# A hybrid decoder layer: table sets of ScalarE asked for by name, and half of an output operand made earlier

**Trace summary.** The page is one execution under the profiler, slowest core; times in us unless marked ns, Lnnn a source line. Parts: engine busy times, 40 slices in busy tenths (PEclk is TensorE's granted clock), DMA queues, the critical chain, the costliest instruction groups (busy, mean ns, idle before and its releaser), DMA issues.

```text
span 1517.6 us, 28032 instructions
## 1 busy us (share of the span) xinstructions
PE 1434.6 (95%) x11722; PEld 1257.8 (83%) x11722; DVE 987.4 (65%) x1713; ACT 700.7 (46%) x1088; POOL 65.3 (4%) x84
## 2 busy tenths in 40 slices
PE   5999987999989999999999998999999999999997
PEld 3887786888867777777777776889999999999997
DVE  4866999799565878888976656665434434345553
ACT  6656633645556323464223456565413314234455
POOL 0000100000000050000001000000000000000000
PEclk9999999999999999999999999999999999999998
DMA  7345444233224425434333223533323323333322
GB/s 230 98 142 147 104 126 140 83 97 93 64 63 105 89 72 134 117 97 113 91 95 91 60 64 91 153 104 125 85 84 93 89 84 93 89 84 93 93 86 83
DMA packets 282514, 153.46 MB, mean 101 GB/s; under 512 B 37428, under 2 KB 273132, under 8 KB 282381
## 3 DMA queue, kind: packets, MB, share of 16 engines
q1 hardware_dynamic: 282245, 151.15, 35.4%
q10 hardware_dynamic: 144, 0.52, 0.1%
HBM read 135.06 MB, written 17.00 MB: 100 GB/s over the span
## 4 chain that ended last, share of the span: by engine, by line
PE 59%; DVE 6%; ACT 3%; issue 2%; DMA 2%; SPq 0%; ACTq 0%; DVEq 0%
PE ps L1412 53%; DVE of L2131 1%; PE ps L1557 1%; PE ps L1585 1%; DVE w_lo L1764 1%; DVE xT L1802 1%; DMA w_raw<-in_w_up 1%; ACT L1034 1%; DVE op_lo L2171 0%; DVE yb L1793 0%; PE ps L1499 0%; DMA tt_dram<-Xp 0%; PE ps L1733 0%; DMA out_y_p<-yrow 0%; ACT L1248 0%
## 5 line engine op out<-in xcount | busy, mean ns | idle before, releaser
L1030 ACT ACTIVATE w_hi<-w_raw 128x1024 fp32r<-128x1024 f32 (+3 forms) x258 | 231.9, 901 | 226.4 <-DMA w_raw<-in_w_down 121.8
L1764 DVE TENSOR_TENSOR w_lo<-w_raw,w_hi 128x1024 fp32r<-128x1024 f32 (+3 forms) x258 | 266.5, 1033 | 69.7 <-ACT w_hi L1030 68.8
L1412 PE MATMUL ps<-hh_hi,w_hi 128*128 128x256 f32 (+1 forms) x960 | 175.9, 325 | 3.8 <-ACT hh_hi L1118 1.9
L1412 PE MATMUL ps<-hh_lo,w_hi 128*128 128x256 f32 (+1 forms) x960 | 178.4, 325 | 0.0
L2131 DVE SCALAR_TENSOR_TENSOR of<-gl,wdw,of 128x512 f32<-128x512 f32 x240 | 177.1, 777 | 1.0
L1412 PE MATMUL ps<-hh_hi,w_lo 128*128 128x256 f32 (+1 forms) x960 | 173.9, 323 | 0.0
L1802 DVE TENSOR_TENSOR xT<-xT,ps 128x512 f32<-128x512 f32 (+2 forms) x152 | 84.0, 553 | 124.2 <-PE ps L1412 123.8
L1412 PE MATMUL ps<-u_hi,w_hi 128*128 128x512 f32 (+2 forms) x768 | 149.9, 330 | 12.3 <-DVE xT L1802 7.0
L1412 PEld LDWEIGHTS ps<-hh_hi,w_hi 128*128 128x128 f32 x960 | 144.1, 188 | 20.1 <-issue 3.2
L1412 PEld LDWEIGHTS ps<-hh_hi,w_lo 128*128 128x128 f32 x960 | 145.2, 188 | 14.0 <-issue 1.0
L1412 PEld LDWEIGHTS ps<-hh_lo,w_hi 128*128 128x128 f32 x960 | 144.0, 188 | 14.9 <-issue 2.4
(11 more groups left out here) (288 smaller groups left out, 1796.0 us busy)
## 6 DMA issues: line engine op xcount, KB each, us to landing
w_raw<-in_w_up SPq DMA_DIRECT2D x64, 512.0 KB, 4.2
w_raw<-in_w_in SPq DMA_DIRECT2D x48, 512.0 KB, 4.3
w_raw<-in_w_down SPq DMA_DIRECT2D x64, 256.0 KB, 2.8
w_raw<-in_w_down SPq DMA_DIRECT2D x32, 512.0 KB, 3.8
w_raw<-in_w_out SPq DMA_DIRECT2D x16, 512.0 KB, 3.8
w_raw<-in_w_ple_gate SPq DMA_DIRECT2D x16, 512.0 KB, 3.9
qt<-qkv_dram SPq DMA_DIRECT2D x8, 768.0 KB, 6.1
xin<-in_x_prompt SPq DMA_DIRECT2D x8, 512.0 KB, 6.7
```

What stands on the lines that cost most here:

```text
L1030: nc.scalar.activation(w_hi[job.slot][:, 0:job.kts, 0:job.m], w_raw[job.slot][:, 0:job.kts, 0:job.m], ACT.Copy).then_inc(w_hid, 1)
L1412: last = nc.tensor.matmul(dst, weights[w][:, k, 0:m], rows[:, lo:hi], start=n == 0, stop=n == size - 1)
L1764: nc.vector.tensor_tensor(w_lo[job.slot][:, 0:job.kts, 0:job.m], w_raw[job.slot][:, 0:job.kts, 0:job.m], w_hi[job.slot][:, 0:job.kts, 0:jo ...
```

**Timings so far.**

| | before |
|---|---|
| median of 3 runs | 1522.44 us (1521.54 to 1524.13) |
| the profiled execution | 1519.37 us, span 1517.6 us |
| PE busy | 1434.6 us, 95% |
| DVE busy | 987.4 us, 65% |
| ACT busy | 700.7 us, 46% |
| chain that ended last, by engine | PE 59%, DVE 6%, ACT 3%, issue 2%, DMA 2% |

**Computes.**

```python
h = rmsnorm(x, g_mix)
proj = h @ w_in                                   # q, k, v | z | b, a logits | GLU
qkv = silu(causal_depthwise_conv(qkv_full, w_short))
o, s_new = gated_delta_rule(l2norm(q), l2norm(k), v, g, beta, s0)   # chunked scan
o = rmsnorm(o, g_o) * silu(z)
glu = glu_in[..., :CONV_CH] * sigmoid(glu_in[..., CONV_CH:])
cv = causal_depthwise_conv(conf_full, w_dw) + b_dw                  # width 31
cf = (cv - mu) * rsqrt(var + EPS)                                   # per group of 64 channels
cv = silu(cf * g_cln + b_cln)
x = x + concatenate([o, cv], -1) @ w_out
x = x + square(relu(rmsnorm(x, g_mlp) @ w_up)) @ w_down
x = x + (p_emb @ w_ple) * sigmoid(rmsnorm(x, g_ple) @ w_ple_gate)
y = rmsnorm(x, g_final)
```

**Change tried.** Each stage of ScalarE that needs a table set now calls `table(name)` as its first statement, ahead of its waits; it issues a load when the name differs from that of the last call. The logarithm and the exponential use one set, `natural_log_exp_and_others`. For segment 0, rows 4 to 7 of the output operand are copied and split at four slots 8 to 3 ahead of the output projection, behind the norm of their convolution rows; rows 0 to 3 keep their place behind the scan and are packed two to a slot. The remainder of rows 4 to 7 goes to a tile of its own, `op0_conv_lo`.

```diff
--- before.py
+++ after.py
@@ -325,7 +325,7 @@
     for p in range(CT):
         put(half("ga", 1, p) + 3, "dc", p)
     for k in range(KT):
-        put(max(scan_end + 1, o0 - 2 + k // 2), "op", 0, ORDER[k])
+        put([o0 - 8, o0 - 7, o0 - 6, o0 - 3][k] if k < CT else max(scan_end + 1, o0 - 2 + (k - CT) // 2), "op", 0, ORDER[k])
     for k in range(KT):
         put(half("z", 1, 0) + 4 + 2 * k, "xr", 0, k)
     for g in range(3):
@@ -543,6 +543,7 @@
         u_fifth = [at(M0, "u0_hi4", [P, TS[0]], F32R, off=65536), at(MX, "u0_lo4", [P, TS[0]], F32R, off=12288)]
         op = [[at(MX, f"op{s}_{n}", [P, KT, TS[s]], F32R, off=32768 + 17408 * i)
                for i, n in enumerate(("hi", "lo"))] for s in range(2)]
+        op0_conv_lo = at(MX, "op0_conv_lo", [P, CT, TS[0]], F32R, off=22528)
         pp = [[at(GR, f"pp{s}_{n}", [P, PK, TS[s]], F32R, off=4352 * i) for i, n in enumerate(("hi", "lo"))] for s in range(2)]
         yrow = [at(MX, f"yrow{n}", [P, D], off=21504 + 4096 * n) for n in range(2)]
 
@@ -735,6 +736,9 @@
 
         def stat_bank(s, c):
             return ps[:, 5 if s and c else 6, 0:PIECES[s][c][1] - PIECES[s][c][0]]
+
+        def op_rows(s, x, k):
+            return op0_conv_lo[:, k - PR, :] if s == 0 and x and k >= PR else op[s][x][:, k, :]
 
         def xs_of(i):
             return xs[i if i < HT else i % 2]
@@ -1024,6 +1028,13 @@
         @block.scalar
         def _(act):
             ac = Chain(act, ach)
+            loaded = [None]
+
+            def table(name):
+
+                if loaded[0] != name:
+                    nc.scalar.preload_act_table_set(name)
+                    loaded[0] = name
 
             def split_hi(job):
                 act.wait_ge(ld_w[job.slot], 16 * (job.j // 3 + 1))
@@ -1059,6 +1070,7 @@
                 nc.scalar.activation(yb[n][:, lo:hi], src, ACT.Copy, scale=wsh[:, SC - 1, j:j + 1]).then_inc(freed(job, c), 1)
 
             def take_gb(job, c):
+                table("sigmoid_and_others")
                 src, lo, hi = out_of(job, c)
                 s, p = job.s, job.i
                 if p:
...
@@ -1138,6 +1152,7 @@
 
 
             def row_sums(tiles):
+                table("natural_log_exp_and_others")
                 for i in tiles:
                     n = tokens_of(i)[0]
                     act.wait_ge(ld_x[i], 16)
...
@@ -1277,6 +1299,7 @@
                 nc.scalar.activation(cn[:, 0:w], cn[:, 0:w], ACT.Exp, scale=-0.5).then_inc(cv_r, 1)
 
             def norm_out(s, p):
+                table("silu_and_others")
                 act.wait_ge(cv_n, CONV[(s, p)] + 1)
                 for m in range(CT) if p == CT else [p]:
                     rows = of[:, PR + m, HALF:HALF + NS] if p == CT else of[:, PR + m, 0:HALF]
@@ -1284,8 +1307,11 @@
                 last.then_inc(cv_out, 1)
 
             def operand(s, k):
-                act.wait_ge(o_mm, GATE[TILES[s][HT - 1]] + 1)
-                act.wait_ge(b7, SEVEN[("got", TILES[s][HT - 1])] + 1)
+                if s or k < PR:
+                    act.wait_ge(o_mm, GATE[TILES[s][HT - 1]] + 1)
+                    act.wait_ge(b7, SEVEN[("got", TILES[s][HT - 1])] + 1)
+                else:
+                    act.wait_ge(uw_mm, 2 * HT)
                 if k >= PR:
                     act.wait_ge(cv_out, CONV[(s, k - PR)] + 1)
                 nc.scalar.activation(op[s][0][:, k, :], of[:, k, 0:TS[s]], ACT.Copy).then_inc(op_hi, 1)
...
@@ -1337,7 +1365,6 @@
 
             act.dma_start(gbc[:, :], a["g_mix"].to_broadcast([P, D])).then_inc(ld_g, 16)
             act.wait_ge(init, 1)
-            nc.scalar.activation(ltok[:, 15:16], eps[:, :], ACT.Ln)
             row_sums(TILES[0])
             split_hi(JOBS[0])
             for stage in BEFORE:
@@ -1408,7 +1435,7 @@
                     if not w:
                         ready(job, c, i, x)
                     k = ORDER[i] if job.kind == "out" else i
-                    rows = u_rows(s, x, job.first + k) if job.kind == "down" else rhs[x][:, k, :]
+                    rows = u_rows(s, x, job.first + k) if job.kind == "down" else op_rows(s, x, k) if job.kind == "out" else rhs[x][:, k, :]
                     last = nc.tensor.matmul(dst, weights[w][:, k, 0:m], rows[:, lo:hi], start=n == 0, stop=n == size - 1)
                 if end == size:
                     last.then_inc(own_mm if job.own else mm, 1)
@@ -2168,7 +2195,9 @@
 
             def operand(s, k):
                 dve.wait_ge(op_hi, s * KT + ORDER.index(k) + 1)
-                nc.vector.tensor_tensor(op[s][1][:, k, :], of[:, k, 0:TS[s]], op[s][0][:, k, :].bitcast(F32), ALU.subtract).then_inc(op_lo, 1)
+                if s == 0 and k >= PR:
+                    dve.wait_ge(tt_st, 16)
+                nc.vector.tensor_tensor(op_rows(s, 1, k), of[:, k, 0:TS[s]], op[s][0][:, k, :].bitcast(F32), ALU.subtract).then_inc(op_lo, 1)
 
             def p_rows(i):
                 (c0, n), s, e = local(i), seg(i), PES.index(i)
```

**Forecast.** TensorE, busy 95% of the span, was taken to bound the kernel. The terms 3.3 + 1.7 + 2.8 + 1.2 + 0.5 = 9.5 us came off 1522.4 us, giving 1512.9 us, range 1508.5 to 1517.5.

**Effect.** The edit saved 1.6% of the run time.

The changed kernel took 1497.95 us, median of 4 runs (1497.58 to 1501.27), against 1521.99 us for the kernel before in the same comparison: a ratio of 0.9843 (95% interval 0.9823 to 0.9862), 21 to 27 us less. The forecast was 1512.9 us, with a range down to 1508.5: the direction was right, and the gain was two and a half times the forecast one.

What follows compares the result with a forecast made beforehand.

Steps and rivals of the forecast that it cites:

- The end of the scan: End of segment 0's scan: three of six loads go, bringing the Sigmoid's eviction, awaited 6.73 us, about 3.3 us forward.
- the first output job: First output projection job: with half the operand made earlier, the rest is ready in time, 2.8 us gained.
- The start: Start of the kernel: the exponential's load lies on the path to TensorE's first transposes, 1.2 us gained.
- elsewhere, by the waits, TensorE stands idle for VectorE or a DMA: All other places: TensorE waits for VectorE or a DMA, and the tail's transposes hide the load; 0.5 us gained.
- The clock: Behind the 6.73 us idle at the scan's end: granted clock 0.59 costs about 2 us, of which 1.7 us returns.
- The strongest way to a slower kernel: Early copies and subtractions wait for the last convolution's norm, holding evictions and weight splits: second stall, about 1526 us; slower 0.05.

Runs made afterwards that it cites:

- the second trace of the kernel before: The kernel before run once more with no edit, for a second trace: 1523.5 us (1520.07 to 1526.78), ratio 1.001; the traced execution took 1523.93 us.

**Why the prediction was right about the places it named and wrong about the time.**

- **The main cause.** One table set for logarithm and exponential takes 56 of 108 loads from ScalarE, 71.3 us of its time, and about a fifth of that came off the span, as shorter waits of TensorE and less time at its low clock. The tables alone brought 1521.5 us down to 1506.1 us; doubling the 52 loads that are left cost 14.1 us for 66.7 us of loads. Making half of the output operand during the scan alone brought 1514.7 us.
- **The end of the scan and the first output job: right, one size by luck.** Forecast were 3.3 us of waiting, 1.7 us of clock and 2.8 us at the output job, 7.8 us in all; the traces show 3.2, 1.7 and 3.7 us there, 8.6 us. The wait for the Sigmoid's eviction fell from 6.73 to 3.50 us, by 3.2 us. Three loads less are 3.85 us; the forecast took 0.6 us off for a copy of the operand in the eviction's way, but the copy came behind it, and what took 0.8 us off was ScalarE's wait for VectorE ahead of the Silu, 1.03 us instead of 0.26. The time lost to the low clock behind it halved, 3.4 to 1.7 us. The first output job, from its first matmul to that of the next, takes 5.9 us instead of 9.6, 3.7 us less. With the operand moved alone the kernel gained 5.6 us (3.7 to 7.8), twice the 2.8 us; about half of that went with the clock, as told below.
- **The start: half.** The prediction counted 1.2 us for one exponential's load ahead of the first transposes; that was there (TensorE starts at 13.69 instead of 15.03 us). It left out the second group of row sums, with two loads 18 us later, which hold the eviction of the first job: TensorE's wait there falls from 1.30 to 0.21 us. With the tables changed at the start alone the kernel gained 2.9 us.
- **The step that failed: "elsewhere, by the waits, TensorE stands idle for VectorE or a DMA", 0.5 us.** This was the price of all loads but those at the start and at the scan's end, and they were worth some 8 us. With the tables changed only from the output projection on, the kernel took 1517.3 us, 5.1 us less than before (2.4 to 8.4), in a stretch where the table of TensorE's waits names no ScalarE function that loads a table. All the tables alone gained 16.3 us; without the 2.9 us that they gained at the start and the 4.9 us of waiting and clock at the scan's end, 8.5 us are left. (A pair of traces has 10.9 us there, 2.2 up to late in the scan and 8.7 beside the MLP of segment 0, but 5.1 of the 8.7 are low clock that another trace of the kernel before does not have.) Nor did the table name VectorE and DMA alone: from the output projection on, 5.5 us of waiting are for ScalarE's copies and squares, which have no load of their own but can stand behind one. With only that stretch's tables changed, TensorE's waits for the weight copy and for VectorE's eviction fell from 9.7 to 5.1 us. The releaser in that table is the last link. In the kernel before, at 635.55 us, TensorE waits 1.45 us for a VectorE eviction; VectorE had stood 1.71 us for ScalarE's copy of a weight, and ScalarE had just done two loads of 1.28 us each. After a VectorE that works in order, delay of ScalarE arrives under VectorE's name.
- **The clock, counted at one place only.** The prediction took back 1.7 us of clock at one stall. Over the whole span the time lost to the low clock falls from 23.3 us in the second trace of the kernel before to 18.3 us in the changed kernel's. It differs between executions of one kernel, too: the first traced execution of the kernel before had lost only 17.5 us and was the trace that the sum rested on. Every run has its mean granted clock, and (1 - clock) times span estimates the loss: on average 22.4 us over 17 runs of the kernel before and 16.5 us over four of the changed one beside them, so 5.9 of some 22 us went with the clock. With the operand moved alone it is 19.4 us, 3.0 of the 5.8 us between the means; with every load doubled it is 23.9 us again. So the 1.7 us of one place were too few; which stalls the rest goes with was not separated.
- **Ahead of the waits, not priced by itself.** With the common set but every load behind the waits the kernel took 1504.6 us, 6.0 us more than the changed one. With two sets ahead of the waits, and the operand moved, it took 1513.8 us: by the ratios 8.8 us gained, no clear gain over the operand's move alone (1514.7 us, 5.6 us gained). A load ahead of a wait helps where the engine would have idled; the load in the middle of an inverse root has no wait to hide behind, so only the common set removes it.
- **The strongest way to a slower kernel did not come.** It was that the early copies of the operand hold the evictions behind them. The copy of the last rows stands behind the eviction in ScalarE's order; with the operand moved alone the wait stayed at 6.74 us, and in the changed kernel it became shorter.

The Trainium skill, page "ScalarE: Activation LUTs", section "Table sets: the hidden batching unit", has the rule behind the main cause: a logarithm followed by an exponential costs one load with the set that holds both. The traces agree, 52 loads for 108. The same page of the Trainium skill, section "What ACT_TABLE_LOAD costs", gives 1283 ns for the load and some 1380 ns of drain besides. The load's 1.28 us is what the rows show, but a drain is not seen: a Silu that starts at 411.23 us and takes 0.81 us is followed by the load at 412.06 us and this by the eviction at 413.35 us, without a gap.

What stays open: how the 8.7 us beside the MLP divide between the chains and the clock. Measured against the second trace of the kernel before, traced executions whose tables in that stretch are as before gain -0.1 to 5.3 us in it, those with the common set 4.1 to 9.8 us; the means, 1.6 us over four and 7.1 over seven, are 5.4 us apart, and the ranges overlap as low stretches come and go. Nor is it shown where 2.6 us of the tables' 16.3 us come from: the start, the stretch from there to the output projection, and the rest, changed one at a time, gain 2.9, 5.3 and 5.5 us.

**What to carry to other kernels.**

Don't price a cut in an in-order helper engine by the waits that bear its name alone; look at its whole busy time too. In this kernel some 20% of the time taken from ScalarE came off the span, and most of it outside the waits that the bounding engine put down to the functions that load a table. Follow a wait one engine further back before calling it another engine's. A logarithm and an exponential that always come together want one table set first, and a place ahead of the wait second; then look at which load, of those left, still stands between the last input and an eviction (moving one Silu behind two Sigmoids took a wait from 3.50 to 0.38 us, though the 2.3 us that the kernel gained are not clear of the noise).

**What the runs showed of the hardware.**

- TensorE's clock fell without idle time ahead of it: behind 128 matmuls of 8 columns, back to back, the granted clock was 0.69 over 10 us in one execution of the kernel before, with eight 512-column matmuls at 3.78 us, and 1.00 with 2.11 us behind the same 128 matmuls in the changed kernel; the other trace of the kernel before has no low stretch there either. The levels are those of 1.2 and 2.4 GHz: the 4 us stretches at the bottom show 0.50. The Trainium skill, page "TensorE: Matmul & The Clock Gate", section "What's actually happening", has these two levels as the states of the clock. The traces agree. Of the rise to the upper level the same section of the Trainium skill says that its moment varies; here it is a fall that comes in one execution and not in another.
- Among 22 executions of the unchanged kernel the mean clock went from 0.980 to 0.988 and the time from 1517 to 1525 us, mostly the lower the clock the longer (correlation -0.59). So two traces of one kernel can differ by 5 us; the two here differ by 4.5.
- In the stretch in which TensorE waits for nothing, the first trace of the kernel before ran 0.5% slower than the second at a granted clock of 1.00 in both. What sets this pace was not tried.
